# Where a two-layer decoder step loads its second layer's attention weights: under the last experts, or behind the last scatter

## The chip, the core and the metric

One NeuronCore of a Trainium2 chip runs the whole step as one program. The metric is device time in microseconds; the median of three runs of the kernel before is 1766.57 us (1763.5 to 1767.42). In the profile PE is TensorE (matmul; PEld its weight loads), DVE is VectorE, ACT is ScalarE, POOL is GpSimd and SP is SyncE, which only issues transfers here.

## What is computed

One inference step of a decoder with two layers, in float32, for a prompt of 512 tokens and 8 sequences with 4 new tokens each, 544 tokens in all with 1024 features. Layer 0 mixes tokens by latent attention over a paged cache, layer 1 by sliding-window attention. Each layer ends in a mixture of experts. Cut to what matters here:

```python
for layer in range(2):
    h = rms_norm(x, norm_mix[layer])
    x = x + (mla(h) if layer == 0 else swa(h))
    x = x + hier_moe(rms_norm(x, norm_ffn[layer]))
y = rms_norm(x, norm_final)

def swa_project(h, pos, wqkv, bqkv):
    qkv = h @ wqkv + bqkv
    ...

def hier_moe(xt):
    # each token goes to its two best experts of 32, in the best of 4 groups
    y[token] += weight * (silu(xb @ w_gate[e]) * (xb @ w_up[e])) @ w_down[e]
```

The weights that the change is about are `swa_wqkv`, 1024 x 1536 floats: 6.29 MB.

## The kernel before, in words

Every engine has its own instruction stream, written out by hand; they meet only at semaphores. The 544 tokens lie in on-chip memory `x` as four tiles of 128 rows and one of 32 (`TILES` = 5).

**The expert stage** (`experts(L)` on every engine) walks through 32 experts, each with a block of 64 tokens. SP streams their weights, three matrices of 2 MB each, into three slots in turn; expert 31 uses slot 1 and expert 30 slot 2. When an expert's down projection is done, ScalarE and VectorE evict it and POOL scatters its 64 rows of 4 KB to the tensor `moe_rows_back` in device memory (line 737). After the last expert POOL waits for all scatters (lines 750, 751), looks whether an expert had more tokens than a block, and sets `moe_done` (line 771).

**The way back** is on SP, lines 597 to 604. It waits for `moe_done`, then loads for each of the five tiles the two expert results of every token (`ybuf[T]`, 1 MB; 0.25 MB for the last). Tiles 3 and 4 are issued only when tiles 0 and 1 have landed. `combine(0, T)` on VectorE (line 1786) adds both results, weighted, to `x` and counts `y_added`. Behind the five loads SP issues the cached keys and values of the window (1 MB each, lines 608, 609), then, when four tiles are combined, the output weights of the second layer's attention (line 611), and a copy of the cache (line 614). POOL loads the second layer's bias rows, sinks and masks on its own queue right after `moe_done` (line 776) and adds the output bias to `x` (line 790).

**The second layer's start** on TensorE is at line 2700. It waits for both transfers of `wqkv`, then transposes tile 0 (`hidden(0)`, which waits for the tile's combine), and makes three strips of 512 columns of q, k and v for it (`project`). ScalarE and VectorE evict the transposes. The first and third strips share a bank, so the third waits until VectorE's `strip_in(0, 2)` has evicted the first; in VectorE's stream that stands behind all five combines and a small operation, line 1904. A filler of 11 matmuls (`keep_busy`, line 2589) runs between the experts and this.

```python
pe.wait_ge(sig["wqkv_in"], landed("wqkv_in", 2))
hidden(0)
project(0, 0, KD)
hidden(1)
project(0, KD, 3 * KD)
```

**The weights** `wqkv` occupy the last 48 KB of each partition, the same bytes as slot 2. Before the change SP issues them at the end of the first layer's expert loads (lines 579 to 585): the first 32 KB of each partition (4 MB, `ready` columns) when the gate and up matmuls of expert 30 are done, the remaining 16 KB (2 MB) when its down projection is.

Of the kernel before, what the change touches and what calls it, by code (L numbers as in the profile page):

```python
# [15 lines left out]
KD = D // P  # L16
# [22 lines left out]
QKV = (SH + 2 * SKV) * SD  # L39
NE, NG, EG = 32, 4, 8  # L40
FF = 512
# [14 lines left out]
DMA = 16  # L56
# [76 lines left out]
def slot_of(e):  # L133

    return (2 - e) % SLOTS
# [7 lines left out]
def rows_of(T):  # L143

    return NS if isinstance(T, int) and T == PT else P
# [26 lines left out]
def build(nc, a, o):  # L172
    with ExitStack() as ctx:
# [3 lines left out]
        sig = {}  # L177
# [6 lines left out]
        for name, (base, _) in LATER.items():  # L184
            sig[name] = sig[base]

        def happened(name, k):

            return k + AHEAD + (LATER[name][1] if name in LATER else 0)

        def landed(name, k):

            base, before = LATER.get(name, (name, 0))
            return (k + before if base in POOLS else k + before + AHEAD) * DMA
# [5 lines left out]
        def start_more(eng, L, names):  # L200

            if L:
                for name in names.split():
                    eng.sem_clear(sig["more_" + name])
# [44 lines left out]
        wqkv = mem[:, WORDS - KD * QKV:WORDS].rearrange("p (k n) -> p k n", k=KD)  # L249
# [200 lines left out]
        def _(sp):  # L450
# [74 lines left out]
            def experts(L):  # L525

                start_more(sp, L, "weights")

                def gate_up(e, s):

                    for n, kind in enumerate(("gate", "up")):
                        sp.dma_start(wgt[s][n], a[f"moe_w_{kind}"][L][bass.ds(e, 1)].rearrange("a (p k) f -> p (a k f)", k=KD)
                                     ).then_inc(sig[f"gu{s}_in"], DMA)

                def down(e, s):

                    sp.dma_start(wgt[s][2], a["moe_w_down"][L][bass.ds(e, 1)].rearrange("a (p k) n -> p (a k n)", k=KF)
                                 ).then_inc(sig[f"d{s}_in"], DMA)

                def next_gate_up(e, s):  # L540

                    sp.wait_ge(sig["gu_mm"], happened("gu_mm", NE * L + e - 2))
                    gate_up(e, s)

                def next_down(e, s):

                    sp.wait_ge(sig["d_mm"], happened("d_mm", NE * L + e - 2))
                    down(e, s)

                if L:  # L550
                    sp.wait_ge(sig["wlong_mm"], happened("wlong_mm", 3 * PT + 1))
                else:
                    sp.wait_ge(sig["pv_mm"], happened("pv_mm", PARTS))
                    gate_up(1, 1)
                    sp.wait_ge(sig["oc_mm"], happened("oc_mm", 1))
                    down(1, 1)
                    sp.wait_ge(sig["oTs_mm"], happened("oTs_mm", 1))
                gate_up(0, 2)
                down(0, 2)
                if L:  # L560
                    sp.wait_ge(sig["state_out"], landed("state_out", 2))
                    sp.wait_ge(sig["wpv_mm"], happened("wpv_mm", PT * SUNITS))
                    gate_up(1, 1)
                    down(1, 1)
                sp.wait_ge(sig[OUT_MM[L][0]], happened(*OUT_MM[L]))
                sp.wait_ge(sig["root_ready"], happened("root_ready", ROOT_MOE[L] + TILES))
                gate_up(2, 0)
                for b in range(2):
                    sp.wait_ge(sig[f"xn_out{b}"], landed(f"xn_out{b}", SAVES[b] * (L + 1)))
                down(2, 0)  # L570
                next_gate_up(SLOTS, slot_of(SLOTS))
                with sp.Fori(0, 9) as i:
                    for r in range(SLOTS):
                        next_gate_up(SLOTS * (i + 1) + r + 1, slot_of(r + 1))
                        next_down(SLOTS * (i + 1) + r, slot_of(r))
                next_gate_up(NE - 1, slot_of(NE - 1))
                for e in range(NE - 2, NE):
                    next_down(e, slot_of(e))
                if L == 0:
                    ready = 2 * KD * FF  # L580
                    flat, src = wqkv.rearrange("p k n -> p (k n)"), a["swa_wqkv"][0].rearrange("(p k) n -> p (k n)", k=KD)
                    sp.wait_ge(sig["gu_mm"], happened("gu_mm", NE - 1))
                    sp.dma_start(flat[:, 0:ready], src[:, 0:ready]).then_inc(sig["wqkv_in"], DMA)
                    sp.wait_ge(sig["d_mm"], happened("d_mm", NE - 1))
                    sp.dma_start(flat[:, ready:], src[:, ready:]).then_inc(sig["wqkv_in"], DMA)
                sp.wait_ge(sig["d_mm"], happened("d_mm", NE * (L + 1)))
                n = sp.value_load(lst[0:1, 2 * NE - 1:2 * NE], min_val=0, max_val=LIST)
                with sp.If(n > 0):
                    with sp.Fori(0, n) as i:
                        sp.wait_ge(sig["more_d_mm"], i + 1)  # L590
                        e = sp.value_load(lst[0:1, bass.ds(i, 1)], min_val=0, max_val=NE - 1)
                        for n_, kind in enumerate(("gate", "up", "down")):
                            sp.dma_start(wgt[0][n_], a[f"moe_w_{kind}"][L][bass.ds(e, 1)]
                                         .rearrange("a (p k) f -> p (a k f)", k=KF if kind == "down" else KD)
                                         ).then_inc(sig["more_weights"], DMA)

                sp.wait_ge(sig["moe_done"], happened("moe_done", L + 1))
                for T in range(TILES):
                    if T >= 3:
                        sp.wait_ge(sig[f"ybuf{T % 3}"], landed(f"ybuf{T % 3}", BACKS[T % 3] * L + 1))  # L600
                    n = rows_of(T)
                    sp.dma_start(ybuf[T][0:n, :],
                                 rows_back[2 * T * P:2 * T * P + 2 * n, :].rearrange("(p c) d -> p (c d)", c=2)
                                 ).then_inc(sig[f"ybuf{T % 3}"], DMA)

            experts(0)
            kv = a["cache_swa_kv"][0].rearrange("b w s h d -> w s b (h d)")
            sp.dma_start(kbuf, kv[:, 0]).then_inc(sig["cacheb_in"], DMA)
# [13 lines left out]
            for b in range(NB):  # L622
                for part, src in ((0, qkr[:, SH * SD:]), (1, vb[:, PT, :])):
                    sp.dma_start(out_s[b, P - NT:P, part * SKV * SD:(part + 1) * SKV * SD],
                                 src[b * NT:(b + 1) * NT, :]).then_inc(sig["windows_out"], DMA)
            sp.wait_ge(sig["windows_out"], landed("windows_out", 1 + 2 * NB))
            experts(1)
            for T in range(TILES):
                sp.wait_ge(sig["y_ready"], happened("y_ready", T + 1))
                n = rows_of(T)  # L630
# [1451 lines left out]
        def _(pe):  # L2082
# [313 lines left out]
            def experts(L):  # L2396
# [94 lines left out]
                def turns(i, r):  # L2491

                    e, b, _, _ = place(i, r)
                    if not (isinstance(e, int) and e + 1 >= NE):
                        fetched_T(e + 1, 1 - b, 3 * i + (r + 1) // 2)
                    if not (isinstance(e, int) and e + LOOK >= FETCHES):
                        numbers(e + LOOK, 1 - b)
                    hidden_T(e)
# [387 lines left out]
```

## Time and profile before

| | us |
|---|---|
| median of three runs | 1766.57 |
| lowest and highest | 1763.50, 1767.42 |
| the profiled execution | 1769.54 |
| its span, first to last instruction | 1767.80 |

PE is busy for 1671.2 us of the span (95%), DVE for 655.7, ACT for 380.8 and POOL for 217.1. The mean granted TensorE clock is 0.978 of full speed. The busy time of the DMA engines is shown by the page in 40 slices of 44.2 us each. The first expert stage takes the slices from about 530 to 972 us; the second layer's attention follows. A matmul of the program in float32 appears as two MATMUL records, so a strip of 8 matmuls is "x16". The trace names every piece of on-chip memory `mem` and every result bank `ps`, and a helper's line (2086 for matmuls, 2091 for transposes) stands for all its callers; the time tells which one it was.

### The profile page before, as it was taken

The page shows a single profiled execution, that of the slowest core. Times are in us where ns is not written, and L with a number is a line of the kernel's source. Part 1 is how long each engine was busy: PE and PEld are TensorE (multiplying, and loading weights), DVE is VectorE, ACT ScalarE, POOL GpSimd, SP SyncE. Part 2 cuts the span into 40 slices and gives each one's busy share as a digit, 9 for nine tenths or more (in the row PEclk, how much of TensorE's full clock was granted, in tenths as well). Part 3 has the DMA queues.
Part 4 walks back from the last instruction along what each step waited for, and adds up shares of the span by engine and source line. Part 5 has one row for each costly group of instructions (what it writes and reads, how often), then busy time and mean ns, then how long its engine had stood idle before and what let it go on. Part 6 is the DMA issues. An engine that isn't in the chain of part 4 may idle for free.

```text
span 1767.8 us, 27896 instructions
## 1 busy us (share of the span) xinstructions
PE 1671.2 (95%) x9782; PEld 823.5 (47%) x9783; DVE 655.7 (37%) x1610; ACT 380.8 (22%) x878; POOL 217.1 (12%) x313
## 2 busy tenths in 40 slices
PE   7899899989899999999999799999999999999995
PEld 5466665554544444444443345455444444444432
DVE  2334477842422222222221656763422222222214
ACT  2233345530111111111111224342011111111112
POOL 1232014500001010101010200000001010101000
PEclk9999989999999999999999899999999999999998
DMA  6154139975389999999999800035799999999994
GB/s 186 52 156 119 28 106 304 308 275 226 120 335 405 420 414 423 413 418 416 416 414 390 327 1 1 21 144 188 294 386 421 412 422 414 418 408 418 407 420 179
DMA packets 84883, 513.81 MB, mean 291 GB/s; under 512 B 20821, under 2 KB 43302, under 8 KB 58586
## 3 DMA queue, kind: packets, MB, share of 16 engines
q1 hardware_dynamic: 66378, 463.45, 65.3%
q0 software_dynamic: 18416, 49.16, 8.6%
q8 instruction: 58, 0.95, 0.2%
q14 instruction: 31, 0.25, 0.0%
HBM read 499.65 MB, written 26.52 MB: 298 GB/s over the span
## 4 chain that ended last, share of the span: by engine, by line
PE 79%; DMA 8%; DVE 6%; ACT 2%; issue 2%; DVEq 1%; SPq 1%; ACTq 1%; POOLq 0%
PE ps L2086 70%; PE ps L2091 9%; DMA mem<-in_moe_w_up 4%; ACT mem L802 2%; DMA mem<-moe_rows_back 1%; DMA mem<-in_cache_mla 1%; DMA mem<-in_x_sample 1%; DVE mem L1379 1%; DMA moe_rows_back<-mem 1%; SPq L483 1%; DVE mem L1865 0%; ACTq L983 0%; DVE mem L1791 0%; DVE mem L1904 0%; DVE mem L1836 0%
## 5 line engine op out<-in xcount | busy, mean ns | idle before, releaser
L2086 PE MATMUL ps<-mem 128*64 128x512 f32 (+14 forms) x8398 | 1505.3, 475 | 50.8 <-ACT mem L802 15.9
L2086 PEld LDWEIGHTS ps<-mem 128*64 128x64 f32 (+5 forms) x8398 | 659.2, 146 | 812.0 <-issue 732.9
L802 ACT ACTIVATE mem<-ps 128x512 f32<-128x512 f32 (+7 forms) x358 | 193.2, 546 | 545.3 <-PE ps L2086 386.6
L2091 PE MATMUL ps<-mem 64*128 64x64 f32 (+3 forms) x1384 | 204.1, 283 | 38.3 <-ACTq L983 8.0
L2091 PEld LDWEIGHTS ps<-mem 64*128 64x128 f32 (+3 forms) x1384 | 169.4, 183 | 123.6 <-issue 96.3
L1704 DVE TENSOR_TENSOR mem<-mem,ps 64x512 f32<-64x512 f32 x64 | 44.1, 690 | 397.4 <-ACT mem L1052 397.3
L737 POOL DMA_INDIRECT moe_rows_back<-mem x64 | 57.3, 896 | 809.2 <-DVE mem L1722 800.9
L1052 ACT ACTIVATE mem<-ps 64x512 f32<-64x512 f32 x64 | 37.6, 588 | 510.9 <-PE ps L2086 510.8
L1379 DVE STREAM_TRANSPOSE mem<-mem 128x2560 f32<-128x2560 f32 x32 | 89.2, 2824 | 16.1 <-DMA mem<-in_cache_mla 16.0
L1722 DVE COPY mem<-ps 64x512 f32<-64x512 f32 x64 | 44.4, 693 | 133.4 <-PE ps L2086 133.2
L687 POOL DMA_DIRECT2D mem<-in_cache_mla x96 | 51.5, 536 | 77.9 <-PE ps L2086 70.6
L1684 DVE COPY mem<-ps 64x512 f32<-64x512 f32 x30 | 20.8, 694 | 91.0 <-PE ps L2086 91.0
L1121 ACT ACTIVATE mem<-mem 128x256 f32<-128x256 f32 (+1 forms) x64 | 30.3, 474 | 63.2 <-DVEq L1870 63.2
L660 POOL DMA_DIRECT2D mem<-in_cache_mla x64 | 34.5, 540 | 66.3 <-issue 66.3
L727 POOL DMA_INDIRECT mem<-moe_rows_in,mem x32 | 31.5, 985 | 67.6 <-issue 67.6
L1865 DVE CUSTOM_DVE_ANT_0 mem<-ps,mem 128x256 f32<-128x256 f32 (+1 forms) x64 | 26.3, 448 | 26.8 <-PE ps L2086 24.4
L710 POOL DMA_DIRECT2D moe_rows_in<-mem x10 | 5.3, 535 | 227.9 <-DVE mem L1528 227.9
L1713 DVE COPY mem<-ps 128x256 f32<-128x256 f32 x64 | 27.2, 424 | 15.1 <-PE ps L2091 7.6
L1622 DVE TENSOR_TENSOR mem<-mem 128x320 f32<-128x320 f32 x64 | 31.1, 486 | 3.9 <-issue 2.8
L1791 DVE SCALAR_TENSOR_TENSOR mem<-mem 128x1024 f32<-128x1024 f32 (+1 forms) x16 | 20.5, 1281 | 25.9 <-DMA mem<-moe_rows_back 25.2
L819 ACT ACTIVATE mem<-mem 128x1024 f32<-128x1024 f32 x10 | 10.6, 1057 | 79.0 <-DVEq L1493 59.4
L1629 DVE TENSOR_SCALAR mem<-ps 64x1 f32 (+1 forms) x64 | 9.6, 150 | 48.3 <-PE ps L2086 45.4
(240 smaller groups left out, 538.0 us busy)
## 6 DMA issues: line engine op xcount, KB each, us to landing
mem<-in_moe_w_gate SPq DMA_DIRECT2D x64, 2048.0 KB, 15.6
mem<-in_moe_w_up SPq DMA_DIRECT2D x64, 2048.0 KB, 20.6
mem<-in_moe_w_down SPq DMA_DIRECT2D x64, 2048.0 KB, 21.1
mem<-in_cache_mla POOLq DMA_DIRECT2D x160, 160.0 KB, 3.8
mem<-in_cache_mla SPq DMA_DIRECT2D x96, 160.0 KB, 4.6
mem<-moe_rows_back SPq DMA_DIRECT2D x8, 1024.0 KB, 8.3
mem<-in_mla_wkv_b SPq DMA_DIRECT2D x8, 512.0 KB, 6.1
mem<-in_mla_wo SPq DMA_DIRECT2D x1, 4096.0 KB, 14.2
```

Source lines behind the costliest of these rows:

```text
L660: g.dma_start(pages_flat[par][:, bass.ds(j * ROW, ROW)], a["cache_mla"][0][bass.ds(page, 1)].rearrange("a p c -> p (a c)")).then_inc(sig[f ...
L687: g.dma_start(pages[b % 2][:, j, :], a["cache_mla"][0][bass.ds(at[n], 1)].rearrange("a p c -> p (a c)")).then_inc(sig[f"late_pages{b % 2}" ...
L727: g.indirect_dma_start(out=xe[b][0:BLK, :], out_offset=None, in_=rows_in, in_offset=bass.IndirectOffsetOnAxis(ap=fetch_at[b][0:BLK, 0:1].b ...
L737: g.indirect_dma_start(out=rows_back, out_offset=bass.IndirectOffsetOnAxis(ap=store_at[b][0:BLK, 0:1].bitcast(U32), axis=0), in_=ye[b][0:B ...
L802: return act.activation(out, in_, ACT.Copy)
L1052: act.activation(sg[BLK:2 * BLK, :], ps[0:BLK, b, :], ACT.Silu).then_inc(sig["silu_ready"], 1)
L1379: v.transpose(keysT[u % 2][:, g * QUARTER * ROW:(g + 1) * QUARTER * ROW], pages_flat[b % 2][:, n * QUARTER * ROW:(n + 1) * QUARTER * ROW]) ...
L1622: v.tensor_tensor(onehot[b], rankm[:, :, cols(q, 1)].broadcast_to([P, TILES, BLK]), spread[b].unsqueeze(1).broadcast_to([P, TILES, BLK]), ...
L1704: v.tensor_tensor(hid[0:BLK, :], sg[BLK:2 * BLK, :], ps[BLK:2 * BLK, b, :], ALU.mult).then_inc(sig["hid_ready"], 1)
L1722: v.tensor_copy(ye[b][0:BLK, FF:D], ps[BLK:2 * BLK, 2 + b, :]).then_inc(sig["y1_ready"], 1)
L2086: return pe.matmul(out, lhsT, rhs, start=start, stop=stop)
L2091: return pe.transpose(out, in_, ident[at:at + n, at:at + n])
```

## The change

In `experts(L)` on SP the two loads of `wqkv`, with their two waits, are taken out from behind the expert loads. They are issued instead in the loop that loads the rows back, for the first layer: the first part behind tile 0's rows, the second part behind tile 1's, without a wait of their own. Sizes, addresses and the semaphore stay the same, and no other engine's stream changes.

```diff
@@ -576,13 +576,6 @@
                 next_gate_up(NE - 1, slot_of(NE - 1))
                 for e in range(NE - 2, NE):
                     next_down(e, slot_of(e))
-                if L == 0:
-                    ready = 2 * KD * FF
-                    flat, src = wqkv.rearrange("p k n -> p (k n)"), a["swa_wqkv"][0].rearrange("(p k) n -> p (k n)", k=KD)
-                    sp.wait_ge(sig["gu_mm"], happened("gu_mm", NE - 1))
-                    sp.dma_start(flat[:, 0:ready], src[:, 0:ready]).then_inc(sig["wqkv_in"], DMA)
-                    sp.wait_ge(sig["d_mm"], happened("d_mm", NE - 1))
-                    sp.dma_start(flat[:, ready:], src[:, ready:]).then_inc(sig["wqkv_in"], DMA)
                 sp.wait_ge(sig["d_mm"], happened("d_mm", NE * (L + 1)))
                 n = sp.value_load(lst[0:1, 2 * NE - 1:2 * NE], min_val=0, max_val=LIST)
                 with sp.If(n > 0):
@@ -602,6 +595,11 @@
                     sp.dma_start(ybuf[T][0:n, :],
                                  rows_back[2 * T * P:2 * T * P + 2 * n, :].rearrange("(p c) d -> p (c d)", c=2)
                                  ).then_inc(sig[f"ybuf{T % 3}"], DMA)
+                    if L == 0 and T < 2:
+                        ready = 2 * KD * FF
+                        part = slice(0, ready) if T == 0 else slice(ready, KD * QKV)
+                        sp.dma_start(wqkv.rearrange("p k n -> p (k n)")[:, part],
+                                     a["swa_wqkv"][0].rearrange("(p k) n -> p (k n)", k=KD)[:, part]).then_inc(sig["wqkv_in"], DMA)
```

## Rows read from the trace of the kernel before

**Rows 1.** The page's slices: busy share of the DMA engines in tenths.

```profile
DMA  6154139975389999999999800035799999999994
```

**Rows 2.** The chain of waits, 900 to 1060 us: start, us, what.

```profile
963.03 8.14 DMA moe_rows_back<-mem
...
972.11 4.76 DMA mem<-moe_rows_back
...
976.89 13.20 DMA mem<-moe_rows_back
```

**Rows 3.** Timeline of PE, 960 to 1012 us: start, us, what, idle before.

```profile
963.73 9.71 PE L2086 MATMUL ps<-mem 128*128 128x512 f32 x22 [2.31 <-issue]
979.80 1.94 PE L2091 MATMUL ps<-mem 128*128 128x128 f32 x8 [6.36 <-issue]
983.04 9.19 PE L2086 MATMUL ps<-mem 128*128 128x512 f32 x16 [1.29 <-ACT mem L1106]
...
992.95 7.03 PE L2086 MATMUL ps<-mem 128*128 128x512 f32 x16
1001.68 7.13 PE L2086 MATMUL ps<-mem 128*128 128x512 f32 x16 [1.70 <-DVEq L1808]
1008.65 2.80 PE L2091 MATMUL ps<-mem 128*128 128x128 f32 x24
```

**Rows 4.** Timeline of DVE, 960 to 1012 us: combines, and line 1904.

```profile
976.98 2.65 DVE L1791 SCALAR_TENSOR_TENSOR mem<-mem 128x1024 f32<-128x1024 f32 x2 [14.82 <-DMA mem<-moe_rows_back]
...
990.12 2.65 DVE L1791 SCALAR_TENSOR_TENSOR mem<-mem 128x1024 f32<-128x1024 f32 x2 [1.57 <-DMA mem<-moe_rows_back]
992.93 2.62 DVE L1791 SCALAR_TENSOR_TENSOR mem<-mem 32x1024 f32<-32x1024 f32 x2 [0.16 <-issue]
995.71 5.11 DVE L1904 TENSOR_SCALAR mem<-mem 128x16 f32<-128x16 f32 x1 [0.16 <-issue]
```

**Rows 5.** Timeline, 925 to 1020 us: issues of SP and POOL.

```profile
931.49 0.34 SPq L537 DMA_DIRECT2D mem<-in_moe_w_down  x1
...
940.47 0.34 SPq L583 DMA_DIRECT2D mem<-in_swa_wqkv  x1
...
956.48 0.34 SPq L585 DMA_DIRECT2D mem<-in_swa_wqkv  x1
...
972.11 9.37 SPq L602 DMA_DIRECT2D mem<-moe_rows_back  x5
972.71 0.60 POOL L776 DMA_DIRECT2D mem<-in_swa_bqkv  x1 [8.78 <-issue]
...
982.04 3.55 SPq L609 DMA_DIRECT2D mem<-in_cache_swa_kv  x1
```

**Rows 6.** DMA issues of three stretches: count, KB each, median us to landing.

```profile
mem<-in_moe_w_down SPq DMA_DIRECT2D x1, 2048.0 KB, 24.6
...
mem<-in_swa_wqkv SPq DMA_DIRECT2D x1, 4096.0 KB, 25.7
...
mem<-in_swa_wqkv SPq DMA_DIRECT2D x1, 2048.0 KB, 15.0
```

**Rows 7.** DMA queues: packets, MB, share; SP's 940 to 943, POOL's 975 to 991.

```profile
q1 hardware_dynamic: 84, 1.29, 101.2%
...
q0 software_dynamic: 368, 1.45, 25.6%
```

**Rows 8.** Stretches of 1 us: busy PE, PEld, DVE, ACT, POOL; PEclk, DMA share, GB/s.

```profile
986.00:987.00 1.00, 1.00 (x2) 0.44 (x2) 0.93 (x2) 0.24 (x2) 0.00 (x0) 0.50 1.05 381
987.00:988.00 1.00, 1.00 (x3) 0.38 (x2) 1.00 (x1) 0.00 (x0) 0.00 (x0) 0.89 0.96 393
```

**Rows 9.** The chain of waits at the second layer's end: its last scatter.

```profile
1736.46 2.58 DMA moe_rows_back<-mem
```

**Rows 10.** By tile and line: cache loads to landing (min/median/max); first bias-added output strip.

```profile
DMA to landing us min/median/max: 12.9/14.2/15.4
...
L1889 DVE TENSOR_TENSOR mem<-mem,ps x8: 681/686/687, 1130.5 to 1232.3; 128x512 f32<-128x512 f32 x8
```

## The prediction

> **What bounds the kernel now.** I first read the page's slices: the DMA engines are at 0.9 or more in every slice of the first expert stage, at 0.8 in the slice from 972 us on, and idle in the three behind it [rows 1]. So at the boundary between the layers the DMA engines are either the limit or free, and the boundary decides what a moved load costs.
>
> Then the chain of waits across the boundary [rows 2]. Three transfers follow each other: the last scatter (8.14 us), the load of tile 0's rows (4.76 us), and the wait for tile 3's rows (13.20 us). Tile 3's rows arrive at 990.1; two combines and a slow small VectorE instruction of 5.11 us follow [rows 4], and TensorE's third strip starts at 1001.68.
>
> Then TensorE's timeline [rows 3]. Before its first transposes of the second layer (line 2700) it waits until **both** parts of the attention weights have landed. In this run that wait costs nothing: the parts, issued at 940.47 and 956.48 [rows 5], land 25.7 and 15.0 us later [rows 6], at 966.2 and 971.5, and the first transposes start at 979.80, right after tile 0's combine. From there TensorE's own work runs to 992.95 + 7.03 = 999.98. The third strip then waits 1.70 us for VectorE. So TensorE has a slack of only 1.7 us against its restart at 979.80.
>
> **The change, part by part.**
>
> *The waits and issues removed* (lines 582 to 585). SP waited there only for matmuls; the next thing it waits for, the last down projection, comes later anyway. Two issues of 0.34 us leave and come back inside the loop: they delay the issues of tiles 1 and 2 by up to 0.7 us, behind transfers that take longer than that. Cost nothing; 0.7 us without that cover.
>
> *The expert weights ahead of the removed loads.* The last down weights, issued at 931.49, landed 24.6 us later at 956.1 [rows 5, 6]. Part 0 (4.19 MB) landed 10.1 us after that, part 1 (2.10 MB) 5.3 us after part 0. SP's transfers thus land in the order of issue, and part 0 took no time from the weights ahead of it. Gain nothing; the upper end is the half microsecond or so by which the last gate and up matmuls could start sooner.
>
> *The last scatter.* It is issued at 963.03, behind matmuls that do not change. Before, it ran beside the weight loads and took 8.14 us [rows 2]; the second layer's last scatter has no weight load beside it and takes 2.58 us [rows 9]. After the change the first layer's has none either. I take 2.58: a gain of 5.56 us. SP's first row load goes out at 972.11 - 5.56 = 966.55. The other end is no gain; a loss is excluded, since it has less traffic beside it.
>
> *The gate.* SP's queue then holds tile 0's rows (1.05 MB), part 0 (4.19), tile 1's rows (1.05), part 1 (2.10), tile 2's rows. Up to the end of part 1 that is 8.39 MB. The rate: part 0's 4.19 MB in 10.1 us is 0.415 MB per us, so 20.2 us. The highest rate that I saw with the queue at full share is 1.29 MB in 3 us, 0.43 [rows 7], which makes it 19.5 us.
>
> POOL issues its own constants 0.6 us behind SP [rows 5], on its own queue. From 975 to 991 these held 25.6% of all 16 engines, 4.1 us [rows 7]. They were through by 991, 18.3 us after POOL's first issue at 972.71; now that is 985.5, ahead of the end of part 1. So all 4.1 us lie ahead of the gate. The lower end is nothing, if the weights, in larger packets (84 for 1.29 MB on SP's queue, 368 for 1.45 MB on POOL's), leave them behind.
>
> The fixed part: tile 0's rows took 4.76 us, of which 1.05 MB at 0.415 is 2.53, so 2.2 us from issue to first byte and from last byte to the count.
>
> Sum: 966.55 + 2.2 + 20.2 + 4.1 = 993.1. The gate opens at **993.1**, where TensorE used to restart at 979.80.
>
> The Trainium skill, page "SBUF — State Buffer", section "Summary: rules for kernel authors", says to reckon about 358 GB/s for loads from HBM. By that the 8.39 MB would take 23.4 us and the loss below would be 14.8 us. The rows show 415 to 431 GB/s in this kernel, so the measured rate stands in the sum.
>
> *TensorE behind the gate.* From the first transposes to the point at which the third strip may start, TensorE needs 999.98 - 979.80 = 20.2 us. In that stretch it restarts at half clock: it had been idle for 6.36 us, the granted clock is 0.50 from 986 to 987, 0.89 in the next microsecond [rows 3, 8], that is 1.2 GHz, then 2.4. After the change it idles longer, from 973.4 to 993.1, and restarts at the same lower level. I take the same 20.2 us. The ends: full clock at once, which saves 9.19 - 7.03 = 2.2 us on the first strip and about 1 on the transposes; or the whole first strip at half clock, 2 x 7.03 - 9.19 = 4.9 us more.
>
> The third strip then starts at 993.1 + 20.2 = 1013.3 instead of 1001.68: **11.6 us later**.
>
> *Who else waits.* VectorE: tile 2's rows land 2.5 us behind the gate, tile 3's 5.1, tile 4's 5.7, at 998.8. Two combines at 2.65 [rows 4] bring VectorE to about 1003.5. Its eviction of the first strip is done by about 1005 (1007 if it meets POOL's adds, as it did before in the 5.11 us). TensorE needs it at 1013.3: 6 us of cover or more; without it the loss grows by what is missing. The cached keys and values are behind tile 4 in the queue. Before, they were in at 982.04 + 15.4 = 997.4, 7.3 us after tile 3's rows [rows 5, 10]; now at about 1005.5. They are needed for the transposes of 1008.65 [rows 3], now at 1020.3: covered by 15 us. The output weights go out some 8 us later than before; the first result made with them is added at 1130.5 [rows 10]. Behind the third strip everything follows TensorE, which is near full from there, so I carry the 11.6 us to the end undiminished.
>
> **Sum.** -5.56 for the scatter, and from there a gate that opens 26.5 us after SP's first issue, where the restart used to come 7.7 us after it (979.80 - 972.11): +18.8, less TensorE's slack of 1.7. That is +11.6 us. The profiled execution took 1769.54 (span 1767.80 and 1.74 around it), which is 2.97 above the median of the runs, 1766.57. So I expect about 1781.1 on the profiled execution's footing and **1778.2 as median**.
>
> The Trainium skill, page "DMA: Bandwidth & Descriptors", section "Rules for kernel authors", says to issue a DMA early and wait for it late. By it the change would give up the whole covered time of both parts, 10.1 + 5.3 = 15.4 us. The trace agrees in the direction, and its rows leave 11.6 of it.
>
> **The rivals.**
>
> *The gate does not bind* (the other side). If both parts landed before 981.5, the boundary would keep the scatter's gain: everything from SP's issue on moves 5.6 us forward, 1761.0. For it: the scatter is on the chain, and TensorE has 1.7 us of slack. Against: 8.39 MB would have to move in 15 us less 2.2, that is 0.66 MB per us, half as much again as the highest rate. Chance 0.03. Between, with the gate around 981.5 and within 3.5 us, no change: 0.04.
>
> *POOL's loads cost nothing and the rate is the highest seen.* The gate opens at 966.55 + 2.2 + 19.5 = 988.3, a loss of 6.8 us, 1773.4. For it: the larger packets on SP's queue [rows 7]. Against: the engines are full, so POOL's share has to come from somewhere. Chance 0.08.
>
> *SP's queue keeps no order.* Then tiles 2 and 3, issued by the time tile 0 lands, share the engines with the weights: 2.10 MB more ahead of the gate, 5.1 us, a loss of 16.7, 1783.3. For it: the 16 engines run separately. Against: the three landings in order of issue. Chance 0.05.
>
> *The change does not do what it says*: the scatter stays at 8.14 us, because its time is not the weight loads' doing. Then the gate opens 5.56 us later, a loss of 17.2, 1783.8. Against: the 2.58 of the second layer. Chance 0.05.
>
> **How the numbers follow.** The case of the sum has the 0.75 that the rivals leave, with losses of 8 to 15 us by the ends of the clock, the rate and POOL's share. A measurement of this kernel can tell about 0.2%, 3.5 us, from no change. Slower by more than that: 0.75 + 0.08 + 0.05 + 0.05 = 0.93; same 0.04; faster 0.03. The range goes from 1771.5 (+4.9: cheapest rate, no cost of POOL's, part of the clock's gain) to 1783.5 (+16.9: the last two rivals).
>
> **What would show it.** In the changed profile: a last scatter of about 2.6 us; SP's first row load near 966.5; TensorE idle from 973.4 to about 993 and its first transposes at the landing of part 1, not at tile 0's combine; the third strip near 1013 with no wait for VectorE. It is wrong if the transposes start before 985, if the scatter keeps its 8 us, or if the stretch behind the third strip gives time back.

## The result, and the profile after

The changed kernel takes 1782.52 us in the median of 7 runs (1776.82 to 1783.84). The kernel before, run beside it, takes 1766.57 (1763.50 to 1775.21). The ratio is 1.0076 with a 95% interval of 1.0056 to 1.0096: slower by 13.4 us, 9.9 to 17.0. The median lies 4.3 us above the forecast of 1778.2 and 1 us inside the upper end of the range, 1783.5. The profiled execution took 1782.52 with a span of 1780.9; before they were 1769.54 and 1767.8, so the spans differ by 13.1 us.

The page's slices of the changed kernel, DMA share in tenths, beside [rows 1]:

```profile
DMA  6153148875489999999996900034799999999994
```

The 22nd slice (935 to 980 us) falls from 9 to 6, the one behind it rises from 8 to 9. Work of the DMA engines has moved across the boundary, out of the last experts' time.

The chain of waits of the changed kernel, 900 to 1075 us (start, us, what):

```profile
962.12 3.84 DMA moe_rows_back<-mem
...
966.90 0.34 SPq L595
...
968.24 25.08 DMA mem<-in_swa_wqkv
993.32 0.04 issue
993.37 1.99 PE ps L2089 x8
```

Beside [rows 2] the reader sees three transfers become two. The scatter takes 3.84 instead of 8.14 us. The loads of tile 0's and tile 3's rows are gone from the chain; in their place stands one load of the weights, part 1, issued at 968.24 and landed at 993.32. TensorE starts right behind it.

TensorE's timeline of the changed kernel, beside [rows 3] (lines are 2 lower in its code, SP's row load 7):

```profile
962.66 11.40 PE L2084 MATMUL ps<-mem 128*128 128x512 f32 x22 [2.14 <-issue]
993.37 1.97 PE L2089 MATMUL ps<-mem 128*128 128x128 f32 x8 [19.30 <-DMA mem<-in_swa_wqkv]
996.62 8.93 PE L2084 MATMUL ps<-mem 128*128 128x512 f32 x16 [1.29 <-ACT mem L1104]
1005.39 1.04 PE L2089 MATMUL ps<-mem 128*128 128x128 f32 x8
1006.27 13.90 PE L2084 MATMUL ps<-mem 128*128 128x512 f32 x32
```

The idle time of 19.30 us ahead of the first transposes names the weights as what ended it. Strips two and three now stand in one row of 32 without a wait between them: the 1.70 us for VectorE are gone. The third strip starts half way through that row, at 1013.3, where it was 1001.68.

VectorE, and the issues of SP and POOL, beside [rows 4, 5]:

```profile
971.84 2.64 DVE L1789 SCALAR_TENSOR_TENSOR mem<-mem 128x1024 f32<-128x1024 f32 x2 [10.60 <-DMA mem<-moe_rows_back]
987.95 2.65 DVE L1789 SCALAR_TENSOR_TENSOR mem<-mem 128x1024 f32<-128x1024 f32 x2 [13.47 <-DMA mem<-moe_rows_back]
...
1006.70 0.17 DVE L1902 TENSOR_SCALAR mem<-mem 128x16 f32<-128x16 f32 x1 [0.17 <-issue]
1006.78 0.87 DVE L1804 SCALAR_TENSOR_TENSOR mem<-ps,mem 128x256 f32<-128x256 f32 x2
```

```profile
966.90 0.34 SPq L595 DMA_DIRECT2D mem<-moe_rows_back  x1
967.29 0.43 SPq L601 DMA_DIRECT2D mem<-in_swa_wqkv  x1
967.77 0.43 SPq L595 DMA_DIRECT2D mem<-moe_rows_back  x1
968.24 0.72 SPq L601 DMA_DIRECT2D mem<-in_swa_wqkv  x1
...
967.50 0.60 POOL L774 DMA_DIRECT2D mem<-in_swa_bqkv  x1 [4.48 <-issue]
```

Tile 0 is combined by 974.5, 19 us before its transposes may start. Tile 1's combine waits 13.47 us for its rows, which stand behind 4 MB of weights in SP's queue. VectorE has evicted the first strip by 1007.7 (line 1804), 5.6 us before TensorE wants it.

What the queues moved ahead of the gate, 970 to 993.3 us, and in 3 us of it, 977 to 980 (packets, MB, share of the 16 engines):

```profile
q1 hardware_dynamic: 538, 8.08, 83.3%
q0 software_dynamic: 368, 1.45, 16.6%
...
q1 hardware_dynamic: 32, 1.05, 81.3%
q0 software_dynamic: 34, 0.21, 17.6%
```

The engines are full up to the gate, and a sixth of them, 3.9 us of 23.3, serves POOL's constants.

### The profile page after: what moved, and what is told of

Read it like the earlier page. It is cut to its first block, busy times and chain, and to the rows that moved or that the text cites. A ratio compares the mean times of both kernels' runs of the same rounds, so it can differ in the third digit from the quotient of the medians.

```text
span 1780.9 us, 27896 instructions
## 1 busy us (share of the span) xinstructions
PE 1672.8 (94%) x9782; PEld 823.4 (46%) x9783; DVE 654.3 (37%) x1610; ACT 380.8 (21%) x878; POOL 217.2 (12%) x313
## 4 chain that ended last, share of the span: by engine, by line
PE 79%; DMA 9%; DVE 4%; issue 3%; ACT 2%; DVEq 1%; SPq 1%; ACTq 1%; POOLq 0%; POOL 0%
PE ps L2084 71%; PE ps L2089 9%; DMA mem<-in_moe_w_up 4%; ACT mem L800 2%; DMA mem<-in_swa_wqkv 1%; DMA mem<-in_cache_mla 1%; DVE mem L1377 1%; SPq L483 1%; DMA mem<-moe_rows_in,mem 1%; DVE mem L1863 0%; DMA mem<-moe_rows_back 0%; DMA mem<-in_mla_w_a 0%; ACTq L981 0%; DMA moe_rows_back<-mem 0%; DVEq L1385 0%
## 5 line engine op out<-in xcount | busy, mean ns | idle before, releaser
L1682 DVE COPY mem<-ps 64x512 f32<-64x512 f32 x30 | 20.8, 693 | 91.1 <-PE ps L2084 91.1
```

## The experiments

Each kernel was timed in five rounds beside the kernel before. "Gain or loss" is the ratio times 1766.57 us. "Third strip" is the time from the issue of the last scatter to TensorE's third strip in the profiled run, less the 38.65 us that it takes before (963.03 to 1001.68); a minus means earlier. This leaves out what differs ahead of the boundary, where the scatter's issue falls between 956.6 and 964.0 in these runs.

| kernel | ratio, 95% interval | gain or loss, us | third strip, us |
|---|---|---|---|
| the change | 1.0076, 1.0056 to 1.0096 | +13.4 | +12.5 |
| weights behind all rows (e1) | 1.0118, 1.0087 to 1.0149 | +20.8 | +20.9 |
| TensorE waits later (e2) | 1.0066, 1.0042 to 1.0091 | +11.7 | +8.5 |
| only part 1 moved (e3) | 1.0000, 0.9980 to 1.0019 | 0.0 | -1.9 |
| no weights loaded (e4) | 0.9972, 0.9952 to 0.9991 | -4.9 | -5.9 |
| more fillers (e5) | 1.0062, 1.0042 to 1.0082 | +11.0 | +13.5 |
| POOL waits for the weights (e9) | 1.0048, 1.0027 to 1.0069 | +8.5 | +8.6 |
| before, two edits (e7) | 0.9980, 0.9961 to 1.0000 | -3.5 | -4.2 |
| split and reordered (e8) | 0.9973, 0.9957 to 0.9989 | -4.8 | -5.8 |
| the same with fillers (e10) | 0.9971, 0.9955 to 0.9987 | -5.1 | -7.1 |
| part 1 in small pieces (e11) | 0.9989, 0.9971 to 1.0006 | -1.9 | -2.6 |
| the same, two edits (e12) | 0.9982, 0.9961 to 1.0003 | -3.2 | -4.6 |

**Which wait is it?** The theory was that TensorE's wait for the weights is the loss. The rivals were the rows that come late, the long idle time with the low clock behind it, and a scatter that is slow for another reason.

*Weights behind all rows.* The two issues move behind the loop's last load:

```diff
-                    if L == 0 and T < 2:
+                    if L == 0 and T == TILES - 1:
                         ready = 2 * KD * FF
-                        part = slice(0, ready) if T == 0 else slice(ready, KD * QKV)
-                        sp.dma_start(...)
+                        for part in (slice(0, ready), slice(ready, KD * QKV)):
+                            sp.dma_start(...)
```

> Both parts of the weights are issued behind all five row loads instead of between them. Theory (TensorE's wait for the weights is what costs): rows 2 to 4, 2.36 MB, now lie ahead of the end of part 1 too, 5.7 us at 0.415 MB per us; the first transposes start near 999 instead of 993.4, and the loss against the kernel before grows from the 13 us of the change to about 19, ratio about 1.011. Rival (the rows of tiles 1 to 4 come late behind the weights, and VectorE's combines are the loss): the rows come as early as before, and the loss shrinks below 8 us, ratio under 1.0045.

```profile
1003.11 1.97 PE L2089 MATMUL ps<-mem 128*128 128x128 f32 x8 [28.84 <-DMA mem<-in_swa_wqkv]
```

The rows came early again: tile 1's combine started at 978.09, before TensorE could use it. The time still grew, by 20.8 us instead of 13.4. The first transposes come 39.1 us behind the scatter's issue (964.01), where the change has 31.3. Of these 7.9 us the bytes ahead of the gate were reckoned to give 5.7; where the other 2.2 went stays open. Late rows are out.

*TensorE waits later.* The wait moves behind the first transposes:

```diff
-            pe.wait_ge(sig["wqkv_in"], landed("wqkv_in", 2))
             hidden(0)
+            pe.wait_ge(sig["wqkv_in"], landed("wqkv_in", 2))
             project(0, 0, KD)
```

> The changed kernel with TensorE's wait for the weights moved behind the first tile's transposes. Theory (the wait): the transposes run when tile 0 is combined, near 974.5, and the first strip starts when part 1 lands, near 993.4, instead of 3.25 us behind that; the loss shrinks from 13 to about 10 us, ratio about 1.0057. Rival (rows late): VectorE's order is unchanged and the time stays that of the change, ratio 1.0076.

```profile
975.52 1.16 PE L2089 MATMUL ps<-mem 128*128 128x128 f32 x8 [1.80 <-DVEq L1792]
993.88 8.95 PE L2084 MATMUL ps<-mem 128*128 128x512 f32 x16 [17.20 <-DMA mem<-in_swa_wqkv]
```

TensorE's timeline has the transposes behind tile 0's combine now, and the wait of 17.20 us ahead of the first strip. The third strip comes 4.0 us earlier than in the change, 0.6 of it by a quicker scatter in this run (3.27 us). The timed loss is 1.7 us smaller, but the two intervals overlap, so the time does not tell the two kernels apart.

*More fillers.* The line between the layers is `keep_busy(32)` instead of `keep_busy(11)` in the changed kernel.

> The changed kernel with 32 filler matmuls instead of 11 between the layers, 28.2 us instead of 9.7, so that TensorE is busy until about 991 and idle for some 2 us ahead of the gate. Theory (the wait for the weights is the loss, and the clock only adds its restart): the gate stays at 993.4; transposes take 1.0 instead of 1.97 us and the first strip 7.0 instead of 8.9, so the third strip comes 2.8 us earlier and the loss falls from 13.4 to about 10.6 us, ratio about 1.006. Rival (the long idle time and the cold clock behind it are the loss): most of the 13 us goes, ratio under 1.003.

```profile
957.50 27.73 PE L2084 MATMUL ps<-mem 128*128 128x512 f32 x64 [2.18 <-issue]
989.08 1.34 PE L2089 MATMUL ps<-mem 128*128 128x128 f32 x8 [3.85 <-DMA mem<-in_swa_wqkv]
991.71 9.62 PE L2084 MATMUL ps<-mem 128*128 128x512 f32 x16 [1.29 <-ACT mem L1104]
```

The gate opened 27.3 us behind SP's first load (961.75), no earlier than in the change, and most of the loss stayed. That rules the idle time out as its cause. The expected 2.8 us did not come, though: the fillers ended 3.85 us before the gate, and the first strip still took 9.62 us. For the clock this run says nothing.

*No weights loaded.* The two issues and TensorE's wait are left out of the changed kernel; its projection then computes with whatever lies in that memory, so this run serves for the time alone.

> The second layer's attention weights are not loaded at all, and TensorE does not wait for them; the projection computes with what lies there. What is left is the boundary with nothing but rows and constants on the queues. Theory: the last scatter takes 3.8 us or less, as in the changed kernel, SP's first row load and everything behind it comes 5 us earlier than in the kernel before, third strip near 996.5, ratio about 0.997. Rival (the scatter's 8 us are not the weight loads' doing): the scatter stays at 8 us and the time at that of the kernel before.

```profile
962.23 3.93 DMA moe_rows_back<-mem
...
967.09 4.83 DMA mem<-moe_rows_back
```

The chain has the scatter at 3.93 us, and SP's first load 4.86 us behind the scatter's issue instead of 9.08. The boundary gains 5.9 us and the time falls by 4.9. Of the 5.9, 4.2 are the scatter's; the other 1.7 are TensorE's wait for VectorE ahead of the third strip, 1.70 us before, which is gone here. So the scatter's gain is real and can be seen; the change pays 18.4 us on top of it (12.5 + 5.9) for loading behind the scatter.

**What the bytes cost.** *Only part 1 moved.* Part 0 is where the kernel before has it; part 1 is issued behind tile 0's rows:

```diff
-                    sp.wait_ge(sig["d_mm"], happened("d_mm", NE - 1))
-                    sp.dma_start(flat[:, ready:], src[:, ready:]).then_inc(sig["wqkv_in"], DMA)
...
+                    if L == 0 and T == 0:
+                        ready = 2 * KD * FF
+                        sp.dma_start(...[:, ready:]...).then_inc(sig["wqkv_in"], DMA)
```

> Part 0 (4 MB) is loaded where the kernel before loads it; part 1 (2 MB) behind tile 0's rows. Theory (the wait, reckoned from the bytes ahead of it): the last scatter runs beside the tail of part 0 alone and takes 5 to 6 us; SP's first row load at about 969.5; ahead of the end of part 1 lie 3.15 MB, so it lands near 980.6, at about the time when the kernel before restarts; third strip 1 to 2.4 us later than before, ratio about 1.001. Rival (each MB moved costs its own share): a third of the bytes moved, a third of the loss, 4.5 us, ratio 1.0025, which the trace must show as a gate that opens near 984.

```profile
961.22 3.62 DMA moe_rows_back<-mem
...
966.17 11.41 DMA mem<-in_swa_wqkv
```

No loss, and no third of one. The scatter took 3.62 us, not the expected 5 to 6, so SP starts early; part 1 then lands 11.4 us behind its issue, and TensorE restarts at 977.63, 16.4 us behind the scatter's issue, where it took 16.8 before. The quicker scatter pays for the later landing. The 1.9 us by which the third strip is earlier are mostly the wait for VectorE, 1.70 us before, which is gone here. The cost is not so much per MB moved; it is the landing of the last byte.

*POOL waits.* In the changed kernel POOL waits for both parts before its constants:

```diff
             experts(0)
+            g.wait_ge(sig["wqkv_in"], landed("wqkv_in", 2))
             for dst, src in ((bqkv, row(a["swa_bqkv"][0])), (bo, row(a["swa_bo"][0])),
```

> The changed kernel, in which POOL waits for both parts of the weights before it issues its bias rows, sinks and masks. Theory (POOL's queue takes 3.9 us of the DMA engines ahead of the gate): the gate opens 22.5 instead of 26.4 us after SP's first row load, and the first transposes come 3.9 us earlier, near 989.5. The constants then land near 1003, still ahead of the third strip, so the loss falls from 13.4 to about 9.5 us, ratio about 1.0055. Rival (the rate of SP's queue is what it is, POOL's traffic takes gaps only): the gate does not move, and the time stays or grows.

The chain, and the queue from 970 to 989.5 us:

```profile
969.64 20.56 DMA mem<-in_swa_wqkv
```

```profile
q1 hardware_dynamic: 548, 8.27, 99.1%
```

SP's queue has the engines to itself, and the gate opens at 990.20, 21.9 us behind SP's first load (968.30), against 26.4 in the change. POOL's constants cost 4.5 us of the gate.

**What a better boundary looks like.** *The kernel before with two edits.* `keep_busy(18)` instead of 11, and `negs`, the operation of line 1904, moved to the place ahead of `hidden(2)`:

```diff
             v.wait_ge(sig["swaconst_in"], landed("swaconst_in", 6))
-            v.tensor_scalar(negs, sinks, -1.0, None, ALU.mult)
             strip_in(0, 2)
...
+            v.tensor_scalar(negs, sinks, -1.0, None, ALU.mult)
             hidden(2)
```

> The kernel before, with 18 filler matmuls instead of 11 (busy until 979.6, where it restarts) and the small VectorE operation that took 5.11 us moved behind the evictions that TensorE waits for. Theory: in the kernel before TensorE's restart at 979.8 and VectorE's path bind within 1.7 us of each other, so only both edits together gain: restart at full clock saves 3.1 us, VectorE's eviction comes 4 to 5 us earlier, third strip near 997 instead of 1001.68, 4.7 us faster, ratio about 0.9973. Rival (the boundary is bound by the landing of tile 3's rows alone): no gain, 1.000.

```profile
976.15 1.13 PE L2091 MATMUL ps<-mem 128*128 128x128 f32 x8 [0.77 <-issue]
978.70 7.13 PE L2086 MATMUL ps<-mem 128*128 128x512 f32 x16 [1.42 <-ACT mem L1106]
```

TensorE restarts after an idle time of 0.77 us, and the first strip takes 7.13 instead of 9.19 us. The third strip gains 4.2 us. The timed gain is 3.5 us, but the interval reaches to 1.0000, no gain. The run does not tell which of the two edits gives what.

*Split and reordered.* On top of "only part 1 moved", TensorE waits behind the first transposes, and VectorE's order becomes:

```diff
             combine(0, 0)
-            combine(0, 1)
             hidden(0)
             means(ROOT_SWA[0], 0, 1)
+            combine(0, 1)
             combine(0, 2)
             inverses(ROOT_SWA[0], 0, 1)
-            combine(0, 3)
-            combine(0, 4)
             v.wait_ge(sig["swaconst_in"], landed("swaconst_in", 6))
-            v.tensor_scalar(negs, sinks, -1.0, None, ALU.mult)
             strip_in(0, 2)
+            combine(0, 3)
+            combine(0, 4)
+            v.tensor_scalar(negs, sinks, -1.0, None, ALU.mult)
             hidden(1)
```

> Part 0 at its old place, part 1 behind tile 0's rows, TensorE's wait for the weights behind the first transposes, and VectorE's order changed: its half of the first transposes before tile 1's combine, its eviction of the first strip before tile 3's combine, the small operation behind tile 4's. Theory: the gate opens near 977.6 as in the kernel with only the split, the first strip starts there instead of 980.9, at full clock if the idle time ahead of it is short, the third strip starts without a wait near 992.5 (in the time of the kernel with only the split, 997.9): about 7 us faster than before, ratio about 0.996. Rival (behind the third strip the path through VectorE binds, since four combines are only moved behind): no gain over the kernel with only the split, ratio 0.999 to 1.000.

```profile
974.80 1.60 PE L2093 MATMUL ps<-mem 128*128 128x128 f32 x8 [1.88 <-DVEq L1796]
979.14 8.62 PE L2088 MATMUL ps<-mem 128*128 128x512 f32 x16 [2.74 <-DMA mem<-in_swa_wqkv]
```

Faster than both kernels: 0.9973 against before, with an interval that ends at 0.9989. The third strip comes 5.8 us earlier than before. The first strip ran in part at half clock behind 2.74 us of idle time: it took 8.62 us instead of the 7.13 of the run before it, which is about what the expected 7 us lack.

*The same with fillers.* `keep_busy(13)` between the layers and `keep_busy(3)` between `hidden(0)` and the wait.

> The kernel with the split loads and VectorE's changed order, with 13 filler matmuls instead of 11 between the layers and 3 more between the first transposes and the wait for the weights. Theory (what is left there is the restart at half clock, 8.62 us for the first strip instead of 7.03): TensorE is never idle for more than 1 us ahead of the first strip, which takes 7.0 to 7.1 us, the transposes 1.1 instead of 1.6; third strip 2 us earlier than without the fillers, ratio against the kernel before about 0.996. Rival (the restart is hidden by VectorE's path): third strip waits for VectorE, no gain, 0.9973.

```profile
979.71 7.13 PE L2088 MATMUL ps<-mem 128*128 128x512 f32 x16 [0.60 <-DMA mem<-in_swa_wqkv]
```

The clock held: 7.13 us, and the third strip at -7.1. In the time, 0.9971 cannot be told from 0.9973.

**Why the scatter was slow.** *Part 1 in small pieces.* In the kernel before, part 1 goes out as 8 transfers; TensorE waits for 9:

```diff
-                    sp.dma_start(flat[:, ready:], src[:, ready:]).then_inc(sig["wqkv_in"], DMA)
+                    for at in range(ready, KD * QKV, FF):
+                        sp.dma_start(flat[:, at:at + FF], src[:, at:at + FF]).then_inc(sig["wqkv_in"], DMA)
...
-            pe.wait_ge(sig["wqkv_in"], landed("wqkv_in", 2))
+            pe.wait_ge(sig["wqkv_in"], landed("wqkv_in", 9))
```

> The kernel before, with part 1 of the weights at its old place but issued as 8 transfers of 2 KB per partition instead of one of 16 KB. Theory (the two queues take turns packet by packet, so a scatter of small packets beside weights of large ones waits for a large one at every turn): the last scatter takes 4 to 5.5 us instead of 8.1, the rows and everything behind them come 2.5 to 4 us earlier, ratio about 0.998. Rival (the scatter ends when SP's queue runs dry, or only the bytes count): the scatter stays at about 8 us, ratio 1.000 or more.

POOL's last scatter and SP's first row load, from the timelines:

```profile
956.58 0.89 POOL L738 DMA_INDIRECT moe_rows_back<-mem  x1 [2.79 <-DVE mem L1723]
```

```profile
963.92 9.51 SPq L603 DMA_DIRECT2D mem<-moe_rows_back  x5
```

SP's first load comes 7.34 us behind the scatter's issue, 9.08 before. Less the same 0.94 between landing and load, the scatter took 6.4 us: better, but outside the 4 to 5.5 expected. Before, the scatter landed at 971.17, just ahead of part 1 at 971.5; here it landed at 963.0, with weights still on their way. What SP's queue moved from 963 to 964 (packets, MB, share); its first row load was issued only at 963.92:

```profile
q1 hardware_dynamic: 105, 0.19, 50.1%
```

So the scatter does not simply end when SP's queue runs dry, and about as many bytes stand beside it as before. Both rivals would have left it near 8 us. The size of the pieces counts (6.4 us here and in the next run, against 8.1 before and 8.4 in the kernel with two edits), but turn-taking as reckoned gives too much; why the scatter still takes 6.4 us stays open. Time: no change that can be told.

*The same, two edits.* Small pieces, 14 fillers, `negs` moved.

> Part 1 in 8 transfers as before, with 14 fillers instead of 11 and the small VectorE operation moved behind the evictions. Theory: the gains add, 2.5 to 4 us of the scatter and some 4 us of the two edits measured without it, third strip 6.5 to 8 us earlier than in the kernel before, ratio about 0.996. Rival (no gain from the packets): the time of the two edits alone, 0.998.

```profile
959.41 6.38 DMA moe_rows_back<-mem
```

The third strip gains 4.6 us, not 6.5 or more: the scatter is again 6.4 us, and the 14 fillers ended 2.35 us too early, so the first strip took 8.53 us. The gains did not add up, and the time does not tell this kernel from the two edits alone.

## Why the prediction was right, and which terms were off

- *The bound.* TensorE's restart with 1.7 us of slack behind it: shown. Its idle time ends with the weights in the change, and the third strip follows that wait in e1, e2 and e9 (+20.9, +8.5 and +8.6 against +12.5). The times come in the same order, but each interval overlaps with the change's.
- *The scatter.* Mis-sized: 2.58 us was taken from the second layer's last scatter, 3.84 was measured, and 3.3 to 4.0 in every kernel with no weights beside it. The gain was 4.3 us, not 5.56. Bytes do not explain it. The queue's views of three scatters in the changed kernel (packets, MB, share), the one issued at 958.43, the one at 962.12, and the second layer's last:

```profile
q0 software_dynamic: 80, 0.17, 20.9%
...
q0 software_dynamic: 80, 0.15, 17.9%
q8 instruction: 1, 0.02, 2.4%
...
q0 software_dynamic: 80, 0.11, 18.7%
```

  The first moved the most and took 2.8 us, the last 2.58. Only the 3.84 us scatter has an instruction load of 0.02 MB beside it; whether that is the cause no run shows, and the 1.3 us stay open.
- *The gate.* 26.5 us behind SP's first load were predicted, 26.4 measured (966.90 to 993.32). Of its terms, POOL's share was taken as 4.1 us; the queue's view gives 3.9, and taking it away 4.5. The rival in which POOL costs nothing is out. So is the queue without order: tile 1's rows landed 20 us after their issue, behind part 0.
- *The rate.* The Trainium skill's 358 GB/s ("SBUF — State Buffer", "Summary: rules for kernel authors") is not what this core shows: 8.27 MB in 19.5 us in e9, 424 GB/s. The measured rate was the one to reckon with.
- *TensorE behind the gate.* 20.2 us predicted, 19.9 measured, with the same restart at the lower level. The granted clock (the third number from the end of each line) is 0.50 (1.2 GHz) up to 1000 us, 0.86 in the next microsecond and then 1.00 (2.4 GHz):

```profile
999.00:1000.00 1.00, 1.00 (x2) 0.34 (x1) 1.00 (x1) 0.32 (x2) 0.62 (x1) 0.50 0.91 241
1000.00:1001.00 1.00, 1.00 (x3) 0.42 (x2) 0.84 (x2) 0.12 (x1) 0.00 (x0) 0.86 1.12 325
```

- *The covers.* VectorE was 5.6 us early, reckoned as 6 or more. No wait for cached keys or output weights stands on the changed kernel's chain: from 1000 to 1270 us it names no transfer.
- *The sum.* 11.6 us predicted. That the third strip comes at 1013.3, as predicted to a tenth, is luck: the scatter was issued 0.9 us earlier in this run and took 1.3 us longer than reckoned, and the gate and TensorE's stretch behind it were 0.1 and 0.3 us shorter. Against the scatter's issue the strip is 12.5 us late. The timed loss is 13.4 us, 9.9 to 17.0, and holds the 11.6. The spans hold 1.5 us more behind the third strip (14.0 from the scatter's issue to the end, less 12.5), so the loss was not carried to the end quite unchanged. One piece can be named: TensorE waits 0.84 us for an expert's gathered rows at 1277.25, and the kernel before does not. The rest stays open.
- *The range.* The last rival's 1783.8 us lies above the upper end of 1783.5 that is said to hold it.

The rival of the other side, a gate that does not bind, gave -5.6; with no gate at all (e4) it is -5.9. That these agree is luck too: 4.2 us of it are the scatter's, reckoned as 5.56, and 1.7 are the wait for VectorE, which the rival left out. And 6.29 MB cannot be loaded in the time that this rival needs.

## What to carry to other kernels

A load that lands under other work costs only what it takes from the transfers beside it (here 4.2 us of the last scatter); put behind the last event of a stage, it competes with what the next stage starts with, and its price is the landing of the last byte that someone waits for, less when that consumer could have started. Reckon it from the bytes ahead of it in its queue, the other queue's share and the measured rate. Moving only as much as lands by the time that the consumer used to start (here 2 of 6 MB) gives the quicker scatter without the loss; a gain in time came only with TensorE's wait and VectorE's order changed as well.

## What the runs showed of the hardware

- Two backed-up queues took turns packet for packet: from 977 to 980 us 32 packets of SP's and 34 of POOL's, and SP's held five times the bytes. The Trainium skill, "DMA: Bandwidth & Descriptors", "Queues, rings and completion order", says that an engine goes round its queues by packets; this stretch agrees. In e11, with small pieces, the counts did not match so (1017 packets of SP's beside 160 of POOL's from 956.5 to 963, where the kernel before had 161 beside 160 from 963 to 971.2), and the scatter took 6.4 us where turn-taking was reckoned to give 4 to 5.5.
- A small VectorE operation took 5.11 us beside POOL's adds [rows 4] and 0.17 in the changed kernel, at 1006.70, where none of them ran. The time did not vanish, it moved: tile 2's combine, 2.65 us before, took 4.60 at 996.11, beside an add of 2.38 that began at 997.24. That the adds are the cause is not shown by an experiment.
